# Hybrid stages: pairs of projections from seven block products, with delta mixes kept in DRAM

### What is the reference?

```python
def hybrid_layer(x, w_in, conv_w, ...):
    proj = jnp.einsum("btd,de->bte", x, w_in)
    (dn_q, dn_k, dn_v, dn_z, dn_b, dn_a, g_q, g_k, g_v, g_z, g_r) = _split(proj, IN_SIZES)
    dn_qkv = jax.nn.silu(causal_short_conv(jnp.concatenate([dn_q, dn_k, dn_v], axis=-1), conv_w))
    ...
    o_dn = gated_delta_rule_chunked(q, k, v, g, beta)                       # 4 heads of 128
    o_dn = head_rms_norm(o_dn, dn_norm_g) * jax.nn.silu(dn_z)
    ...
    o_gla = gla_chunked(gq, gk, gv, log_f)                                  # 4 heads, 64 wide keys
    o_gla = head_rms_norm(o_gla, gla_norm_g) * jax.nn.silu(g_z)
    o = jnp.concatenate([o_dn, o_gla], axis=-1)
    y = jnp.einsum("bte,ed->btd", o, w_out)
    return layer_norm(DEEPNORM_ALPHA * x + y, ln_g, ln_b)
```

### What was edited?

All projections of one width are taken in pairs (k with q, z with v, the two z of a gated pair, its two v). The 2 x 2 blocks of such a pair (two weights by two halves of the inner dimension) times the 2 x 2 blocks of x (halves of the inner dimension by halves of the tokens) are computed from seven products of blocks, where there were eight. The mixes of x are made once per stage by VectorE and GpSimd; x keeps one block overwritten by a mix. The mixes of the weights are made per pair by GpSimd, three ahead of the pair (`begin_weights`) and one in its course (`finish_weights`). ScalarE copies the first two results of a pair out of PSUM; VectorE adds the other five onto what lies in SBUF (`add`). Products "2", "3" and "4" are added in PSUM to what the bank holds. For the double v of a gated pair the tokens are now stationary and 128 columns of weights move. As mixT's first half now holds mixes of x, the four delta heads' mixes go to DRAM after their job and come back before the output projection. Some constants are smaller to make room, r is kept in DRAM, and the scale of the gated q is taken into the eps of its norm.

```diff
+PRODUCTS = "1625734"
+FIRST_OF_BANK, ADDED_ON = "1657", "234"
...
+DELTA_PIECES = (*products_of("kq", 0), *products_of("zv", 1)[:-1], ("sum_k0", 6), ("zv4", 7), ("sum_k1", 6),
+                ("kk0", 7), ("kk1", 6), ("v_tok0", 7), ("v_tok1", 6), ("k_tok0", 7), ("k_tok1", 6), ("qk0", 7), ("qk1", 6))
+GATED_PIECES = (("gate0", 6), ("gate1", 7), *products_of("kq", 0), *products_of("zz", 1), *products_of("vv", 0))
+PAIRS = {DELTA: ("kq", "zv"), GATED: ("kq", "zz", "vv")}
+PAIR_WEIGHTS = {"kq": (1, 0), "zv": (3, 2), "zz": (2, 3), "vv": (4, 5)}
...
+    half_of = lambda k_half, token_half: [m.xT[:, k, token_half * HALF:(token_half + 1) * HALF]
+                                          for k in range(k_half * NK // 2, (k_half + 1) * NK // 2)]
+    b.x_low, b.x_low_k, b.x_high = half_of(0, 0), half_of(1, 0), half_of(1, 1)
+    b.x_sum = [part(m.mixT[:, n // 2, :])[n % 2] for n in range(4)], [part(m.mixT[:, 2 + n // 2, :])[n % 2] for n in range(4)]
+    b.x_sum3 = half_of(0, 1)
+    b.x_sum4 = [*part(m.rows[:]), *part(m.spare[:, D:2 * D])]
...
+    b.x_blocks = {"1": b.x_low, "6": b.x_sum[1], "2": b.x_low_k, "5": b.x_sum[0], "7": b.x_sum3, "3": b.x_sum4, "4": b.x_high}
...
+    b.w_blocks = {}
+    for pair, (first, second) in PAIR_WEIGHTS.items():
+        low, high = ([b.w[i][:, half * NK // 2:(half + 1) * NK // 2, :] for i in (first, second)] for half in range(2))
+        sums = [m.w_sums[:, n, :].rearrange("p (k n) -> p k n", n=P) for n in range(2)]
+        b.w_blocks[pair] = {"1": low[0], "2": high[0], "3": high[1], "5": low[1], "4": low[1], "7": sums[0], "6": sums[1]}
+    b.o_spilled = b.zT
...
+def results_of(b, job, pair):
+
+    first, second = {"kq": lambda: (b.raw[1], b.raw[0]) if JOBS[job] == DELTA else (b.g_q[job - DN_HEADS], b.g_k[job - DN_HEADS]),
+                     "zv": lambda: (b.zT[job % 2], b.raw[2]), "zz": lambda: b.g_z[job - DN_HEADS],
+                     "vv": lambda: b.g_v[job - DN_HEADS]}[pair]()
+    return halves(first), halves(second)
...
-GAPS = {DELTA: (4, 4, 1, 2), GATED: (5, 6, 2, 2), None: (0, 0, 0, 0)}
...
-DVE_SLOTS = {DELTA: {3: "k", 5: "q", "u": "v", "b1": "norm_k", "a2": "decay_q", "b2": "kk0", "a3": "kk1", "a4": "v_tok0",
-                     "b4": "v_tok1", "a5": "k_tok0", "a6": "k_tok1", "b6": "qk0", "a7": "qk1"},
-             GATED: {0: "gate1", 1: "gate", 3: "B"}, None: {}}
-POOL_SLOTS = {DELTA: {2: "difference", 3: "least", 5: "beta", 6: "upper"}, GATED: {}, None: {}}
...
+GAPS = {DELTA: (5, 4, 1, 1, 1), GATED: (5, 4, 4, 2, 1), None: (0, 0, 0, 0, 0)}
...
+DVE_SLOTS = {DELTA: {1: "kq6", 2: "kq7", 3: "kq4", 4: "q", 5: "zv7", 6: "zv3", "u": "v", "b1": "norm_k", "a2": "zv4",
+                     "b2": "decay_q", "a3": "kk0", "b3": "kk1", "a4": "v_tok0", "b4": "v_tok1", "a5": "k_tok0", "b5": "k_tok1",
+                     "a6": "qk0", "b6": "qk1"},
+             GATED: {0: "gate1", 1: "kq6", 2: "kq7", 3: "kq3", 4: "kq4", 5: "zz6", 6: "zz7", 7: "zz3", 8: "zz4", "a0": "vv6",
+                     "a2": "vv5", "a3": "vv7", "a5": "vv3"}, None: {}}
+FIRST_GATED_DVE_SLOTS = {0: "gate1", 1: "kq6", 2: "kq7", 3: "kq4", 4: "zz6", 5: "zz7", 6: "zz4", "b2": "vv6", "b5": "vv5",
+                         "b6": "vv7"}
+POOL_SLOTS = {DELTA: {2: "difference", 3: "least", 4: "kq", 5: "beta", 6: "end"}, GATED: {4: "kq", 5: "zz_begun", 6: "zz"},
+              None: {}}
+GATED_POOL_SLOTS = {3: "zz_begun", 6: "zz"}
...
+            def store_output(job):
+
+                sp.wait_ge(mixed, job + 1)
+                sp.dma_start(m.o_dram[l, job], b.o_spilled[job % 2]).then_inc(o_stored, 16)
...
+            store_output(DN_HEADS - 1)
+            for v, name in enumerate(("kq4", "kq4", "zz4", "zz4", "vv4", "vv4")):
                 wait_piece(len(JOBS) - 1, name)
                 sp.dma_start(b.mod_w[v], m.acc_dram[l, v]).then_inc(w_loaded[v], 16)
+            sp.dma_start(b.mod_bias, a["ada_b_2"][l].rearrange("(v d) -> v d", d=D)).then_inc(mod_bias_loaded, 16)
+            sp.wait_ge(o_stored, 16 * DN_HEADS)
+            for job in range(DN_HEADS):
+                sp.dma_start(m.mixT[:, job, :], m.o_dram[l, job]).then_inc(o_back, 16)
...
-            def project(job, name, i, half):
-                bank = take_bank(job, f"{name}{half}")
-                if half == 0:
-                    pe.wait_ge(w_loaded[i], 16 * (job + 1))
-                for k in range(NK):
-                    last = pe.matmul(m.ps[:, bank, :], b.w[i][:, k, :], m.xT[:, k, half * HALF:(half + 1) * HALF],
-                                     start=(k == 0), stop=(k == NK - 1))
-                    if k == NK - 1:
+            def product(job, pair, n):
+
+                bank, number = take_bank(job, pair + n), pair_number(job, pair)
+                w, x = b.w_blocks[pair][n], b.x_blocks[n]
+                if n == "1":
+                    first = PAIR_WEIGHTS[pair][0]
+                    pe.wait_ge(w_loaded[first], 16 * ((job if first < 4 else job - DN_HEADS) + 1))
+                elif n in "64":
+                    pe.wait_ge(w_sums_ready, 2 * number + (1 if n == "6" else 2))
+                if number == 0 and n in "65":
+                    pe.wait_ge(x_sums_ready, 2)
+                elif number == 0 and n in "73":
+                    pe.wait_ge(x_rest_ready, 3)
+                for at in range(4):
+                    for k in range(NK // 2) if pair == "vv" else (at,):
+                        tokens, out = (slice(at * P, (at + 1) * P),) * 2 if pair == "vv" else (slice(0, HALF),) * 2
+                        moving, still = (w[:, k, :], x[k][:, tokens]) if pair == "vv" else (x[k], w[:, k, :])
+                        last = pe.matmul(m.ps[:, bank, out], still, moving,
+                                         start=(n in FIRST_OF_BANK and k == 0 and at == 0), stop=(k == NK // 2 - 1),
+                                         skip_group_check=(n in ADDED_ON or pair == "vv"))
+                    if at == 3:
                         last.then_inc(filled[bank], 1)
                     yield
+
+            def products_in_turn(job, pair):
+                for n in PRODUCTS:
+                    yield from product(job, pair, n)
...
-                for i, name in enumerate("kqv"):
-                    for half in range(2):
-                        yield from project(job, name, i, half)
-                gate = project_gate(job)
+                yield from products_in_turn(job, "kq")
+                for n in PRODUCTS[:-1]:
+                    yield from product(job, "zv", n)
+                rest = product(job, "zv", PRODUCTS[-1])
...
+            def take_first(j, pair):
+
+                evict(j, pair + "1", results_of(b, j, pair)[0][1])
+
+            def take_second(j, pair):
+
+                evict(j, pair + "2", results_of(b, j, pair)[0][0])
...
+            def begin_weights(j, pair):
+
+                w, before = b.w_blocks[pair], pair_number(j, pair) - 1
+                for i in PAIR_WEIGHTS[pair]:
+                    pool.wait_ge(w_loaded[i], 16 * ((j if i < 4 else j - DN_HEADS) + 1))
+                if before >= 0:
+                    job = j if PAIRS[JOBS[j]][0] != pair else j - 1
+                    at = PAIRS[JOBS[job]].index(pair) - 1 if job == j else len(PAIRS[JOBS[job]]) - 1
+                    bank, n = place[job, PAIRS[JOBS[job]][at] + "7"]
+                    pool.wait_ge(filled[bank], n + 1)
+                st.settle(pool.tensor_tensor(w["7"], w["3"], w["5"], ALU.subtract))
+                st.settle(pool.tensor_tensor(w["5"], w["5"], w["1"], ALU.subtract))
+                pool.tensor_tensor(w["6"], w["3"], w["5"], ALU.subtract).then_inc(w_sums_ready, 1)
+                pool.wait_ge(w_sums_ready, 2 * before + 3)
+
+            def finish_weights(j, pair):
+
+                w, number = b.w_blocks[pair], pair_number(j, pair)
+                bank, n = place[j, pair + "5"]
+                pool.wait_ge(filled[bank], n + 1)
+                pool.tensor_tensor(w["4"], w["2"], w["6"], ALU.subtract).then_inc(w_sums_ready, 1)
+                pool.wait_ge(w_sums_ready, 2 * number + 2)
...
+            begin_weights(0, "kq")
+            pool.wait_ge(x_sums_ready, 2)
+            for n in range(2):
+                pool.tensor_tensor(b.x_sum4_pairs[n], b.x_low_k_pairs[n], b.x_sum2_pairs[n], ALU.subtract).then_inc(x_rest_ready, 1)
+            pool.wait_ge(small_done, 1)
+            pool.tensor_tensor(b.x_sum3_whole, b.x_low_whole, b.x_sum3_whole, ALU.subtract).then_inc(x_rest_ready, 1)
+            finish_weights(0, "kq")
+            begin_weights(0, "zv")
...
+            def add(j, pair, n):
+
+                (first_low, base), (second_low, second_high) = results_of(b, j, pair)
+                if n == "6":
+                    wait_freed(dve, j, pair + "1")
+                elif n in "57":
+                    wait_freed(dve, j, pair + {"5": "6", "7": "5"}[n])
+                src, free = wait_filled(dve, j, pair + n)
```

(141 more changed lines are left out.)

158 lines of the change are left out of this document (84 added, 74 removed).

### What does the profiler show before the change?

How to read it: one execution, slowest core, us unless ns; L and a number is a source line. 1 busy time by engine, 2 the same in 40 slices (tenths; PEclk the granted TensorE clock), 3 DMA queues, 4 the chain that set the end, 5 groups by cost and what they waited for, 6 DMA issues and landing times. The chain is left out here.

```text
span 4259.9 us, 78616 instructions
## 1 busy us (share of the span) xinstructions
PE 3886.8 (91%) x33982; PEld 2372.5 (56%) x33982; DVE 2145.2 (50%) x3195; ACT 1002.0 (24%) x1744; POOL 829.4 (19%) x646
## 2 busy tenths in 40 slices
PE   8999998899999988999999999876999999999973
PEld 4555654445555545665545567543666665566642
DVE  4565356445553556566666222215666787522214
ACT  3333223133332221222210000003444540000002
POOL 2222011032210110000000433321221300233320
PEclk9999999999999999999999999987999999999996
DMA  4233202333331113545442999983000111699995
GB/s 137 97 105 100 64 20 90 86 94 104 101 96 39 70 59 82 89 76 87 79 165 102 374 419 382 422 342 112 16 1 16 41 41 74 268 420 392 409 422 242
DMA packets 237283, 674.58 MB, mean 158 GB/s; under 512 B 60195, under 2 KB 163363, under 8 KB 209159
## 3 DMA queue, kind: packets, MB, share of 16 engines
q1 hardware_dynamic: 216519, 627.42, 41.3%
q0 software_dynamic: 16896, 33.63, 2.1%
q10 hardware_dynamic: 3520, 8.44, 0.5%
HBM read 621.40 MB, written 52.02 MB: 158 GB/s over the span
## 5 line engine op out<-in xcount | busy, mean ns | idle before, releaser
L2930 DVE TENSOR_TENSOR sb_work<-sb_work,ps 128x256 f32<-128x256 f32 (+2 forms) x66 | 33.7, 510 | 670.3 <-ACT sb_work L2917 670.3
L490 PE MATMUL ps<-sb_xT,sb_work 128*128 128x512 f32 x768 | 358.9, 605 | 8.6 <-ACT sb_x_tok L836 5.5
L490 PE MATMUL ps<-sb_mixT,sb_work 128*128 128x512 f32 x768 | 358.6, 604 | 7.0 <-ACT sb_x_tok L836 5.5
L2917 ACT ACTIVATE sb_work<-ps 128x256 f32<-128x256 f32 (+2 forms) x66 | 30.1, 456 | 994.8 <-PE ps L2885 994.8
L490 PEld LDWEIGHTS ps<-sb_xT,sb_work 128*128 128x128 f32 x768 | 138.5, 192 | 148.7 <-issue 131.9
L490 PEld LDWEIGHTS ps<-sb_mixT,sb_work 128*128 128x128 f32 x768 | 138.3, 192 | 147.0 <-issue 131.8
L2900 PE MATMUL ps<-sb_work 128*32 128x256 f32 x3776 | 212.5, 379 | 0.0
L2885 PE MATMUL ps<-sb_work,sb_xT 128*32 128x256 f32 x3136 | 182.8, 395 | 30.5 <-DMA sb_work<-moe_w_up 26.5
L2816 POOL DMA_INDIRECT scratch_y<-sb_work,sb_const x176 | 176.3, 1002 | 159.8 <-DVE sb_work L2943 109.7
L2885 PE MATMUL ps<-sb_work,sb_mixT 128*32 128x256 f32 x3136 | 180.0, 390 | 25.8 <-DMA sb_work<-moe_w_up 20.9
L2316 DVE TENSOR_REDUCE sb_cols<-ps 128x1 f32<-128x1024 f32 x128 | 150.7, 1219 | 84.6 <-PE ps L2127 84.5
(11 more groups left out here) (528 smaller groups left out, 7363.8 us busy)
## 6 DMA issues: line engine op xcount, KB each, us to landing
sb_work<-moe_w_down SPq DMA_DIRECT2D x42, 2048.0 KB, 7.9
sb_work<-moe_w_gate SPq DMA_DIRECT2D x30, 2048.0 KB, 8.5
sb_work<-moe_w_up SPq DMA_DIRECT2D x30, 2048.0 KB, 13.5
sb_xT<-moe_w_gate SPq DMA_DIRECT2D x15, 2048.0 KB, 14.9
sb_xT<-moe_w_up SPq DMA_DIRECT2D x15, 2048.0 KB, 20.3
sb_mixT<-moe_w_gate SPq DMA_DIRECT2D x15, 2048.0 KB, 14.9
sb_mixT<-moe_w_up SPq DMA_DIRECT2D x15, 2048.0 KB, 20.6
sb_work<-w_in SPq DMA_DIRECT2D x56, 512.0 KB, 4.3
```

What stands on the lines that cost most here:

```text
L490: last = pe.matmul(m.ps[:, bank, :], b.w[i][:, k, :], m.xT[:, k, half * HALF:(half + 1) * HALF], start=(k == 0), stop=(k == NK - 1))
L2917: act.activation(b.act[n % 2][:, 0:strips[n], :], strip_sums(2 + 2 * (n % 2))[:, 0:strips[n], 0:P], ACT.Silu).then_inc(silued, 1)
L2930: dve.tensor_tensor(act, act, strip_sums(2 + 2 * (n % 2))[:, 0:strips[n], P:2 * P], ALU.mult).then_inc(multiplied, 1)
```

### How long did it take before?

| | |
|---|---|
| Time, median of 3 | 4260.26 us (4259.9 to 4260.76) |
| The profiled execution: its own time, its span | 4261.69 us, 4259.9 us |
| Busy, whole span: TensorE, VectorE, ScalarE, GpSimd | 91%, 50%, 24%, 19% |
| Mean DMA rate over the span | 158 GB/s |
| First hybrid stage, 0 to 700 us: TensorE, VectorE, ScalarE, GpSimd busy | 647.55, 373.89, 214.96, 152.13 us |

### Did it help?

New time over old: 1.0062, so slower.

The change makes the kernel slower: 4285.66 us, median of 8 runs (4279.56 to 4291.70), against 4260.08 us (4253.95 to 4262.31), a ratio of 1.0062 (95% interval 1.0051 to 1.0073). The profiled execution took 4298.21 us, a little above the timed ones, so its rows are read for where the time lies and the medians for how much it is.

What follows compares the result with a forecast made beforehand. TensorE was taken to bound both hybrid stages. Removed work worth 97 us for the two, less 24 us of waits, gave 73 us saved and 4187 us, range 4160 to 4230.

Steps and rivals of the forecast that it cites:

- the eight-to-seven cut: 512-column projections in each hybrid stage: seven products for eight remove 96 records at 467 ns, 44.9 us per stage.
- The double v: v projection of the gated jobs: 448 records of 128 columns (55.6 us) replace 256 of 256 (59.2 us), saving 3.6 us.
- 12 us per stage for waits: TensorE's waits in each hybrid stage: an estimated 8 us across the jobs and 4 us at the stage's start.
- there is room on VectorE for the additions: Hybrid stages: VectorE would on average be busy some 364 us in a stretch of about 540.
- The start of the stage: Start of each hybrid stage: exposed sums of x and the convolution of v cost an estimated 4 us.
- The 1.365 us: VectorE's convolutions, between which it takes the products: four operations of 1.365 us each.
- TensorE is the bound: Both hybrid stages: TensorE, busy 557.63 of 586 us in the second's long middle stretch, sets the time.
- The additions' cost on VectorE: Each hybrid stage: 70 additions out of PSUM at 686 ns each add 48 us to VectorE.
- the number of mixes: GpSimd in each hybrid stage: 56 half-size mixes of about 1.2 us each, 66 us.
- The delta mixes' way back from DRAM: Before the out weights: 2 MB cost 5 us of queue at 413 GB/s where VectorE sets the pace; counted as nothing.
- The strongest way to the other side: 140 additions each 0.85 us late hold TensorE's bank: 119 us lost against 97, 4282 us; chance of slower 0.05.

### Why was the prediction wrong?

The kernel was forecast at 4187 us, 73 us faster. It became 25.6 us slower. TensorE's busy time in the two hybrid stages was to fall by 97 us and fell by 45.3; its waits were to cost 24 us, and its idle time there grew by 77.0. The medians of the runs make a ladder, in which each step puts in a part of the change:

| Kernel | us | step |
|---|---|---|
| Before | 4260.1 | |
| Before, with one of eight products left out | 4209.7 | -50.3 |
| The change, with the weights' mixes cut to 4 of 512 columns and the additions taken out of VectorE's program | 4222.4 | +12.7 |
| The same, with additions of 8 of 512 columns back in VectorE's order | 4257.2 | +34.8 |
| The change, all at full width | 4285.7 | +28.5 |

The kernel before measured 4257.1 to 4260.1 us beside these runs, so a step is good to some 3 us.

**The main cause** is the third step with the fourth: the additions tie VectorE and TensorE together, and their work and that of the mixes comes on top. With the additions present but cut to 8 of 512 columns the kernel took 4257.2 us; with them out of VectorE's order, and their banks given free by TensorE itself, 4222.4 us. The products of a pair share two PSUM banks. VectorE takes its instructions in order, so it stands idle before an addition whose product isn't ready (79.5 us in front of 39 additions in one stage), and a convolution ahead of an addition holds up TensorE's next product, which needs the bank (2.77 us in one case). Without the additions, TensorE's waits in front of the projections' products fell from 13.7 to 4.4 us in the second stage. In the kernel before, ScalarE alone copied the projections out of these banks, busy 228 of 736 us, and VectorE read there only the other results that pass through them. The Trainium skill ("PSUM — Partial Sum Buffer", section Engine vs sequencer instructions) says that VectorE's queue is strict FIFO; these rows agree.

**The gain was mis-sized.** The prediction priced the removed records at 467 ns each, the busy time over the count, and the eight-to-seven cut at 90 us for two stages. Taking away just those 192 records, with nothing else changed, lowered TensorE's busy time by 71.3 us and the time by 50.3: part of the products had filled gaps that now stand open (idle time 44.2 to 51.1 and 43.3 to 53.0 us). In the changed kernel the products that are left became dearer: 1,344 records of 512 columns took 666 us in both stages, 496 ns each, so 51 us went and not 90. The double v was to save 3.6 us per stage; its 448 records of 128 columns took 60.2 us for 59.2.

**The waits were mis-sized most.** The prediction gave 12 us per stage for waits. Idle time grew by 38.8 and 38.2 us (44.2 to 82.9, 43.3 to 81.5), and the step that failed is the sentence that on average there is room on VectorE for the additions. VectorE was indeed busy only 458 of 751 us. But averages say nothing of an engine that takes its work in order and shares two banks: with the additions cut short, which frees 35 us of VectorE per stage, the time fell by some 7 us only. The start of the stage, where 4 of the 12 us were to lie, idles 8.4 and 7.2 us longer, and the body of the first gated job alone idles 15.4 us longer in the second stage.

**The clock was left out of the sum.** In the body of the first gated job TensorE waited 7.2 us for a mix of GpSimd, and then ran 5.7 us at 1.2 GHz. The granted clock fell from 0.98 to 0.95 in both hybrid stages. The 672 records of 512 columns in a stage cost 29 ns more each than before, 19 us per stage; that all of it is the clock isn't shown.

**GpSimd and VectorE side by side** were costed as if apart. VectorE's convolution step out of SBUF took 1.28 us alone and 3.25 us beside GpSimd, while its additions out of PSUM kept their 0.69 us. The 1.365 us at which the prediction priced a convolution's operations was already a mean of both kinds, and only two of the four operations are of that group. With the mixes cut to 4 of 512 columns the kernel took 4274.7 us, 11 less than the change: real, but a quarter of what would have made it the main cause. With the additions short as well, the mixes are worth 21.5 us. The Trainium skill ("SBUF — State Buffer", section Who interferes with whom) says that a VectorE instruction with two SBUF inputs contends with a GpSimd instruction that reads SBUF; the trace agrees.

**What was right.** TensorE is the bound in these stages, and leaving out one product of eight does make the kernel faster. The additions' cost on VectorE held (48 us per stage), and so did the number of mixes; a mix took 1.38 us and not 1.2, 77 us per stage for 66. The delta mixes' way back from DRAM was counted at nothing, and the stretch that holds it grew by 0.7 us only. The strongest way to the other side was named as additions that come 0.85 us late each, 119 us in all, 4282 us, with a chance of 0.05. That the time came out near there is luck in the number: TensorE's waits for additions are 38 us in both stages, and the rest stands at mixes, copies, the recurrence's own operations and dearer products.

**What stays open.** The 12.7 us of the rest are not divided further. Candidates are the mixes of x at the start, GpSimd's order, ScalarE's copies, r by way of DRAM (TensorE waits 2.5 and 3.5 us for it) and the new `GAPS`, which hand the steps of filler out otherwise. Rows point at the recurrence: in the second stage its products wait 9.0 us at one line and 8.4 us at another for VectorE without a single addition, where the kernel before with one product of eight left out waits there 0.5 us at most. No run puts the old `GAPS` back. Whether another order of the slots would give the 34.8 us back isn't known either: two new orders in the body of the first gated job won nothing, as the 7.2 us wait became one of 7.5 and then of 9.0 us at other products. The run without additions opens both directions at once, VectorE's wait for the product and TensorE's for the bank, so their shares aren't known. It also took the last 6 us of the additions' work per stage away, so a part of the 34.8 may be work.

### What carries over to other kernels?

When a product is removed from a schedule in which it filled another engine's chain, price it by a run with the product left out and nothing else changed: here 50 us, where busy time over count had promised 90. Work that moves onto an in-order engine is priced by what stands ahead of it and behind it, not by its duration or the engine's average: cutting 140 additions of 0.69 us short won some 7 us, while taking the short ones out of VectorE's order won 35. Whether more banks, or a reader with nothing else to do, would save such a scheme was not tried.

### What did the hardware show beside this?

The costs of the two added kinds of work don't add: cutting the mixes won 11 us, cutting the additions 7, and cutting both 28.5. A repaired wait can simply move on: 7.2, 7.5 and 9.0 us in three orders of the same body. And waits differ in what follows them: behind one of 7.2 us TensorE ran 5.7 us at 1.2 GHz, behind one of 2.77 us it stayed at 2.4 GHz.
